# Two PSUM banks for the value products of attention, with group-norm and next-tile sums moved to the convolution banks

## What was changed

The ring of the value products gets bank 7 beside bank 6, so that neighbouring heads use different banks. The mean and variance sums of the group norm, and the sum of squares for the pre-mixing norm of the next tile (`gb` is 0), leave bank 7 and take their turns in the ring of banks 2 and 3. The sum of squares ahead of the MLP (`gb` is 16), the sums behind the output projection and one gate product of the block selection stay on bank 7. A ring hands out its banks strictly in turn, and a taker waits for the last reader of the bank it gets. No arithmetic and no order of stages changes.

```diff
--- before.py
+++ after.py
@@ -293,7 +293,7 @@
         wo_r = Ring(book, "wo", [2, 3, 4, 5], bank_ends)
         mm_r = Ring(book, "mm", [2, 3], bank_ends)
         sc_r = Ring(book, "sc", [4, 5], bank_ends)
-        pv_r = Ring(book, "pv", [6], bank_ends)
+        pv_r = Ring(book, "pv", [6, 7], bank_ends)
         yst_r = Ring(book, "yst", [6], bank_ends)
         st_r = Ring(book, "st", [7], bank_ends)
         pt_r = Ring(book, "pt", [0, 1, 2, 3])
@@ -409,11 +409,11 @@
                     i, gb, g = a
                     key = ("n", i, gb)
                     if g == 0:
-                        bank, before = st_r.take(key, (a_r, ("ln",) + key))
+                        bank, before = (st_r if gb else mm_r).take(key, (a_r, ("ln",) + key))
                         pe.wait_ge(*g_init.at("ones"))
                         wait_for(pe, before)
                     pe.wait_ge(*a_sq.at(key + (g,)))
-                    bank = st_r.of(key)
+                    bank = (st_r if gb else mm_r).of(key)
                     for j in range(4):
                         q = e.matmul(psb[bank][:], lhsT=onesb[:], rhs=sq4[:, j, :], start=(g + j == 0), stop=(g + j == 4))
                     q.then_inc(*p_stat.up(key + (g,)))
@@ -549,7 +549,7 @@
                 elif kind in ("mean", "var"):
                     i, c = a
                     ends = (v_gn, ("cen", i, c)) if kind == "mean" else (a_gn, ("ln", i, c))
-                    bank, before = st_r.take((kind, i, c), ends)
+                    bank, before = mm_r.take((kind, i, c), ends)
                     wait_for(pe, before)
                     pe.wait_ge(*d_avg.at("in"))
                     pe.wait_ge(*a_gn.at((("zc", "sq")[kind == "var"], i, c)))
@@ -616,7 +616,7 @@
                 elif kind == "nr":
                     i, gb = a
                     act.wait_ge(*p_stat.at(("n", i, gb, 1)))
-                    rstd(("n", i, gb), st_r, (v_h, (i, gb, 7)))
+                    rstd(("n", i, gb), st_r if gb else mm_r, (v_h, (i, gb, 7)))
                 elif kind == "pr":
                     i, gb = a
                     key = ("w" if gb == 8 else "y", i)
@@ -706,7 +706,7 @@
                 elif kind == "rs":
                     i, c = a
                     act.wait_ge(*p_avg.at(("var", i, c)))
-                    e.activation(out=R[:, 5, :], in_=psb[st_r.of(("var", i, c))][:], func=AF.Ln, bias=1e-5).then_inc(*a_gn.up(("ln", i, c)))
+                    e.activation(out=R[:, 5, :], in_=psb[mm_r.of(("var", i, c))][:], func=AF.Ln, bias=1e-5).then_inc(*a_gn.up(("ln", i, c)))
                     act.wait_ge(*a_gn.at(("ln", i, c)))
                     e.activation(out=R[:, 5, :], in_=R[:, 5, :], func=AF.Exp, scale=-0.5).then_inc(*a_gn.up(("rs", i, c)))
                 elif kind == "swish":
@@ -949,7 +949,7 @@
                 elif kind == "cen":
                     i, c = a
                     dve.wait_ge(*p_avg.at(("mean", i, c)))
-                    e.tensor_tensor(out=R[:, 4, :], in0=R[:, 4, :], in1=psb[st_r.of(("mean", i, c))][:], op=ALU.subtract).then_inc(*v_gn.up(("cen", i, c)))
+                    e.tensor_tensor(out=R[:, 4, :], in0=R[:, 4, :], in1=psb[mm_r.of(("mean", i, c))][:], op=ALU.subtract).then_inc(*v_gn.up(("cen", i, c)))
                 elif kind == "rs":
                     i, c = a
                     dve.wait_ge(*a_gn.at(("rs", i, c)))
```

## What the kernel has to compute

```python
def layer(x):
    u = rms_norm(x, pre_mix_g) @ w_in
    a = glu(u_conf); a = conv31(a) + b           # causal, depthwise
    a = silu(group_norm(a))                      # groups of 64 channels: mean, then variance
    b = b_gate * conv3(c_gate * xs)
    c = moba_attention(u_att)                    # 4 heads of 64, softmax(q k^T - alibi) @ v
    d = rglru(conv4(xr)) * gelu(gate)            # block-diagonal gates, then a linear scan
    x = x + rms_norm(concat(a, b, c, d) @ w_out, post_mix_g)
    h = rms_norm(x, pre_mlp_g)                   # mean of x*x over 1024 channels
    return x + rms_norm(relu(h @ w1) ** 2 @ w2, post_mlp_g)
```

## Where the time went without the edit

| | |
|---|---|
| time, median of 3 runs | 3621.49 us (3613.49 to 3817.92) |
| the profiled execution | 3616.75 us |
| its span, slowest core | 3615.0 us (the eight cores 3595.9 to 3615.0) |
| mean granted TensorE clock of that core | 0.973 |
| TensorE (PE) busy | 3366.4 us, 93% |
| VectorE (DVE) busy | 1692.9 us, 47% |
| ScalarE (ACT) busy | 1498.4 us, 41% |
| GpSimd (POOL) busy | 781.7 us, 22% |
| PE on the chain that ended last | 78% of the span |
| DVE and ACT on that chain | 11% and 5% |

### Its profile

One profiled execution on the slowest core, in us unless ns is written; L12 is line 12 of the kernel. 1 busy time (PEld: TensorE's weight loads), 2 busy tenths in 40 slices (PEclk: granted clock), 3 DMA queues, 4 the chain that ended last, 5 costly groups with the idle time before them and its releaser, 6 DMA issues.

```text
span 3615.0 us, 49871 instructions; the slowest of 8 cores (3595.9 to 3615.0 us)
## 1 busy us (share of the span) xinstructions
PE 3366.4 (93%) x15808; PEld 1545.6 (43%) x15808; DVE 1692.9 (47%) x2859; ACT 1498.4 (41%) x2547; POOL 781.7 (22%) x1484
## 2 busy tenths in 40 slices
PE   6699989999899999989999999998999999999987
PEld 2244444444344444434434444444444444444433
DVE  2354453543536355353543635455363553635452
ACT  3544453543435345353343534445342453534401
POOL 2012212122121212212222121221212222121221
PEclk9799999999999999999999999999999999999999
DMA  8278969679697977948879696885978879596686
GB/s 181 32 108 117 168 88 154 111 107 175 100 161 119 137 142 108 176 69 128 161 110 178 98 161 109 122 161 78 158 132 131 155 120 168 84 140 108 102 146 114
DMA packets 223274, 462.45 MB, mean 128 GB/s; under 512 B 25264, under 2 KB 30256, under 8 KB 218928
## 3 DMA queue, kind: packets, MB, share of 16 engines
q0 software_dynamic: 212544, 386.49, 71.8%
q1 hardware_dynamic: 10480, 72.77, 5.9%
HBM read 812.01 MB, written 33.55 MB: 234 GB/s over the span
## 4 chain that ended last, share of the span: by engine, by line
PE 78%; DVE 11%; issue 5%; ACT 5%; DMA 1%; DVEq 0%; ACTq 0%; SPq 0%; POOLq 0%
PE ps L403 26%; PE ps L582 24%; PE ps L539 7%; PE ps L571 6%; PE ps L404 4%; DVE sb_hid L934 3%; PE ps L519 2%; PE ps L501 2%; DVE sb_hid L936 2%; PE ps L428 2%; DVE sb_hA L821 2%; PE ps L442 2%; DVE sb_R L927 1%; PE ps L418 1%; DVE sb_YT L943 1%
## 5 line engine op out<-in xcount | busy, mean ns | idle before, releaser
L388 POOL DMA_DIRECT2D sb_wb<-w x1024 | 540.4, 528 | 1974.5 <-PE ps L404 1283.6
L403 PE MATMUL ps<-sb_hB,sb_wb 128*128 128x512 bf16 x3584 | 878.3, 386 | 39.8 <-DVE sb_hid L936 35.6
L582 PE MATMUL ps<-sb_hid,sb_wb 128*128 128x512 bf16 x4096 | 912.3, 379 | 0.0
L582 PEld LDWEIGHTS ps<-sb_hid,sb_wb 128*128 128x128 bf16 x4096 | 400.7, 98 | 483.4 <-issue 0.4
L686 ACT ACTIVATE sb_pt<-ps 128x512 bf16<-128x512 f32 (+3 forms) x640 | 321.8, 529 | 575.4 <-PE ps L504 259.9
L403 PEld LDWEIGHTS ps<-sb_hB,sb_wb 128*128 128x128 bf16 x3584 | 345.9, 99 | 459.3 <-issue 96.2
L934 DVE TENSOR_SCALAR sb_hid<-ps 128x512 bf16<-128x512 f32 x512 | 352.0, 688 | 363.2 <-PE ps L404 360.4
L403 PE MATMUL ps<-sb_hA,sb_wb 128*128 128x512 bf16 x2016 | 497.9, 388 | 7.5 <-DVE sb_hA L821 7.2
L785 ACT COPY sb_R<-ps 128x512 f32<-128x512 f32 x256 | 149.8, 585 | 799.3 <-PE ps L582 668.3
L936 DVE TENSOR_TENSOR sb_hid<-sb_hid,ps 128x512 bf16<-128x512 bf16 x512 | 352.4, 688 | 54.4 <-DVE sb_hid L934 1.4
L830 DVE TENSOR_TENSOR sb_R<-sb_R,sb_rst 128x512 f32<-128x512 f32 x256 | 172.9, 686 | 391.0 <-ACT sb_rst L600 391.0
(11 more groups left out here) (108 smaller groups left out, 2890.6 us busy)
## 6 DMA issues: line engine op xcount, KB each, us to landing
sb_wb<-w POOLq DMA_DIRECT2D x1024, 256.0 KB, 5.1
sb_wb<-w_in POOLq DMA_DIRECT2D x320, 256.0 KB, 5.7
sb_wb<-w_out POOLq DMA_DIRECT2D x128, 256.0 KB, 4.5
xs<-sb_x SPq DMA_DIRECT2D x12, 2048.0 KB, 12.0
sb_x<-xs SPq DMA_DIRECT2D x12, 2048.0 KB, 13.7
sb_x<-x SPq DMA_DIRECT2D x4, 2048.0 KB, 20.5
out<-sb_x SPq DMA_DIRECT2D x4, 2048.0 KB, 9.1
sb_qaug<-qconst SPq DMA_DIRECT2D x64, 64.0 KB, 4.2
```

Source lines behind the costliest of these rows:

```text
L388: e.dma_start(out=wb[slot][:], in_=w_d[l, j]).then_inc(*d_wb[slot].up(key, 16))
L403: e.matmul(psb[bank][:], lhsT=wt[:, kc, :], rhs=h[:, kc, :], start=(kc == 0), stop=False)
L582: q = e.matmul(psb[bank][:], lhsT=wt[:, k, :], rhs=hid[:, 8 * qt + k, :], start=(qt + k == 0), stop=(qt == 3 and k == 7))
```

## Measured

Run time went down by 1.3%.

The changed kernel takes 3568.4 us (median of 4 runs, 3563.78 to 3779.85); four runs of the kernel before have a median of 3617.49 us. The ratio is 0.9867, 95% interval 0.9838 to 0.9896: 1.3% faster, some 48 us. (The run of 3779.85 us had one die at a lower clock, and the ratio leaves it out.)

The account below looks back on a forecast made before the run. The prediction took TensorE, busy 93% of the span, to bound the kernel. Its terms summed as 3621.5 - 57 + 21 - 8 = 3578 us, with a range of 3550 to 3608 us.

Parts of the forecast that it names:

- The removed wait: First value product of each head waiting for VectorE to free the only bank: 75.9 us, three quarters kept, 57 us off.
- The new wait: Second block-diagonal product waits in banks 2 and 3 until VectorE has subtracted the mean: 1.3 us, sixteen times, 21 us on.
- The clock: Slow matmul stretches behind long waits, such as seven taking 2.53 instead of 1.67 us, get fewer: 8 us off.
- The rival that the freed time would return almost whole as waits for ScalarE and VectorE: Three-quarters share wrong, freed time returns as waits, the 21 us stay: near 3625 us; no chance of its own given.

## Afterwards

### Why the prediction was right on the time and how its terms came out

The main cause of the 1.3% gain is the wait of each head's first value product for VectorE to read the head before out of the one bank. It was 75.9 us and is gone. With the value products put back on one bank and all else kept, the kernel takes 1.0017 (1.0001 to 1.0033) of the time before, and it loses the gain as well (1.0065, 1.0022 to 1.0108) if both banks stay and only the wait is put back. Moving the sums away from bank 7, arranged so that it adds no wait, changes nothing (0.9999, 0.9986 to 1.0012). The move makes room for the second bank and is not a source of the gain.

The prediction was 3578 us in a range of 3550 to 3608 us, and the time is 3568.4 us. It started from 3621.5 us, whereas four runs of the kernel before have a median of 3617.5 us. Its mechanisms held, but the time came out so close in part by luck: two of its three terms were mis-sized, by about as much and to opposite sides.

- **The removed wait, three quarters of 75.9 us kept: 57 us off.** This term was too large. Two runs show it by itself. Both have the sums moved and the second block-diagonal products one hidden block later, so that the new wait is absent, and they differ in the second value bank alone. Between them 76.9 us of waits went and TensorE's idle time fell by 46.0 us (253.6 to 207.6 us), 60% and not three quarters. That VectorE's and ScalarE's pace absorbs part was right. In the changed kernel itself idle time fell by 25.4 us though 75.9 us were removed and 26.7 us added, so 75.9 - 26.7 - 25.4 = 23.8 us came back elsewhere. Of these 12.6 us are hidden blocks waiting for VectorE, and 6.4 us are sums of squares waiting for ScalarE.
- **The new wait, sixteen times 1.3 us: 21 us on.** The wait is there in all sixteen tiles, and in the tile from which it was read it is 1.26 us. Over all tiles it is 26.7 us, 1.67 us each, up to 2.4 us: one tile was taken for all, and the wait was mis-sized by 6 us. Its cost in time is 22 us, shown by a run with the block-diagonal products one hidden block later, which is otherwise the changed kernel and takes 0.9806 of the time before instead of 0.9867. The agreement with 21 us hides two things that the term left out: with the wait gone, 11.1 of its 26.7 us came back as other waits, and TensorE's busy time was 7.1 us shorter (3342.8 to 3335.7 us).
- **The clock, 8 us off.** This term was too small. TensorE's busy time fell by 23.6 us on the slowest cores for the same 15808 matmuls, and by 16.2 us of 45.3 us of span on the mean of the six cores whose matmuls are all in both traces. The second bank alone, in the pair of runs above, took 20.8 us off (3356.5 to 3335.7 us). The new wait acts on this term too: with it, but with the value products back on one bank, TensorE was busy for 3350.9 us. The mean clock of the eight cores rose from 0.977 to 0.982. Behind a single 2.17 us wait of the kernel before, seven matmuls took 2.53 instead of 1.67 us and the granted clock of that stretch was 0.60. Some of those waits being gone, the hidden-block group went from 878.3 to 865.3 us. That TensorE's idle time in these waits lowers the clock was tested: on one value bank, six unread matmuls were laid in front of 45 of the value products that can wait. The wait fell from 76.9 to 36.3 us, the same group from 878.0 to 866.0 us, and the mean clock rose from 0.979 to 0.983.

Together the first and third term gave 57 + 8 = 65 us, and the second bank without the new wait is worth 46.0 + 20.8 = 66.8 us on the slowest cores, 70 us by the ratios (0.9999 against 0.9806). So the split was wrong by 11 us one way and 13 us the other, and the sum hardly at all. That 70 - 22 = 48 us is the measured gain is no further evidence, as all three go back to the same ratios. It says only that the moved sums by themselves change nothing.

The rival that the freed time would return almost whole as waits for ScalarE and VectorE did not come true, as 23.8 of 75.9 us returned. Both engines' shares grew, VectorE's more; the waits of the scores for ScalarE's exponentials went from 22.7 to 21.7 us.

The Trainium skill, in "TensorE: Matmul & The Clock Gate", section "A second HAM failure mode: psum-queue depth-cycling", tells of a kernel in which short idle times between groups of matmuls, as it cycled through PSUM banks, made the clock go back and forth between its two levels. The traces here agree: 0.60 behind a wait of 2.17 us, and the full clock in the same place once that wait is gone. In "PSUM — Partial Sum Buffer", section "Summary: rules for kernel authors", it advises that matmuls which run while another engine reads PSUM should target a different bank, or at least a different quadrant. The changed kernel does so: its value product starts at 1999.94 us, ahead of the read of the head before at 2000.29 us. What that is worth here is the wait that it saves, as two banks with the wait put back were no faster than one (1.0065, 1.0022 to 1.0108).

### What to carry to other kernels

When an accumulator in a single bank makes TensorE wait for its reader, count the wait and also the slower matmuls behind it; here the second was about a third of what the second bank gave, 20.8 of 66.8 us. Of the wait itself count only what later waits will not take back, here 46.0 of 76.9 us. When other users must move into a ring that hands out banks strictly in turn, write down the sequence of takers and look for one that now stands right behind a bank not yet read: moving that taker by a single step of the order was worth 22 us more. What a new wait costs depends on the waits behind it: 22 us for 26.7 us of waits in the changed kernel, about 6 us for 24.4 us while the value products behind it still waited for their one bank.

### What was not expected of the hardware

A wait of about 2 us was enough to bring a spell at the lower clock: the 2.17 us wait that ended at 2029.58 us was followed by a stretch at 0.60. It did not do so each time: behind the wait of 2.17 us that ended at 2901.05 us the same seven matmuls took 1.67 us, at a clock of 1.00. Filling such waits with 270 useless matmuls (65.6 us busy) did not make the kernel slower: the ratio to the kernel before is 0.9972 (0.9942 to 1.0002). The other 15808 matmuls took 22.8 us less, and the wait was 40.6 us shorter, than without the filling.
